# Eight resident pieces for the modulation product, row tiles shared between GpSimd and VectorE, and later places for side work in a projection front

### What is the reference?

```python
mod = c @ w_ada[l] + b_ada[l]
shift, scale, gate = jnp.split(mod, 3, axis=-1)
h = rmsnorm(x, g_norm[l]) * (1.0 + scale[:, None, :]) + shift[:, None, :]
proj = h @ w_in[l]
q, k, v, f_logit, z_a, u, z_b, g_a, g_b = jnp.split(proj, offsets, axis=-1)
log_f = jax.nn.log_sigmoid((f_logit + b_f[l]).astype(jnp.float32))
y_a = forgetting_attention(q.reshape(hs), k.reshape(hs), v.reshape(hs), log_f)
y_a = y_a.reshape(Bsz, S, FOX_WIDTH) * jax.nn.silu(z_a)
y_b = s5_ssm(u, a_re[l], a_im[l], log_dt[l], b_re[l], b_im[l], c_re[l], c_im[l], d_skip[l])
y_b = jax.nn.gelu(y_b)
y_b = y_b * jax.nn.sigmoid(y_b @ w_glu[l] + b_glu[l])
y_b = y_b * jax.nn.silu(z_b)
merged = jax.nn.sigmoid(g_a) * (y_a @ w_up_a[l]) + jax.nn.sigmoid(g_b) * (y_b @ w_up_b[l])
x = x + gate[:, None, :] * (merged @ w_out[l])
return rmsnorm(x, g_final)
```

### Which lines change?

The product `c @ w_ada` has `c` as the stationary and `w_ada` as the moving operand; its result is four rows of 512, which ScalarE and VectorE copy to SBUF and 16 small matmuls turn into columns. Its eight pieces have a buffer each (four in `uT`, and `hT[1]`, `wq`, `wk`, `w32`), so none waits for a product. `x` of block 0 is issued from ScalarE's queue; the transposes of the S5 matrix `c` move from ahead of the product into units 2 to 5. Rows 2 and 3 of each block are scaled by VectorE, rows 0 and 1 stay with GpSimd. Block 0 is evicted by ScalarE alone. The transposes of the next block, the squares, the roots and the loads of `x` get places of their own at later units; the PE part of the side work P/Q/m comes four units behind P, where it was two; f and g come two and three units later. In the second stage the late weights are issued one at a time, one every second group from group 4 to 24, where they came in three bursts at groups 4, 8 and 12.

```diff
     for key in W.uses:
         if key[0] == "G":
             W.by[key] = "D"
+        elif key[1] == 0:
+            W.by[key] = "A"
         else:
             W.by[key] = "AD"[turn % 2]
             turn += 1
...
+        if s >= 2:
+            W.dve[at + 3 + (s == 2)].append(("root", s))
+        t = W.turn[s - 1]
+        for k in range(4):
+            W.pe[first(s - 1) + t[k]].append(("turn", s, k))
+            (W.dve if k % 2 else W.act)[first(s - 1) + t[k] + 1].append(("turned", s, k))
+
     for g in range(32):
-        t = 6 + (9 * g) // 2
+        t = 10 + (9 * g) // 2
         W.dve[t].append(("P", g))
         W.dve[t + 1].append(("Q", g))
-        W.pe[t + 2].append(("m", g))
-        W.act[t + 3].append(("m", g))
-        W.dve[t + 3].append(("m", g))
-        W.sp[t + 4].append(("m", g))
+        W.pe[t + 4].append(("m", g))
+        W.act[t + 5].append(("m", g))
+        W.dve[t + 5].append(("m", g))
+        W.sp[t + 6].append(("m", g))
     for b in range(16):
         t = 153 + (21 * b) // 5
         W.dve[t].append(("t", b))
         W.act[t + 2].append(("t", b))
         W.sp[t + 3].append(("t", b))
+    for sl in range(4):
+        W.pe[sl + 2].append(("c", sl))
+        W.dve[sl + 3].append(("c", sl))
     for q in range(4):
         t = W.at[("G", q + 1, q)]
         if q < 3:
     for ch in range(NCH):
         t = W.at[("V", 2 * ch + 1, 3)]
         W.act[t + 1].append(("f", ch))
-        W.pe[t + 2].append(("f", ch))
-        W.dve[t + 3].append(("f", ch))
-        W.pe[t + 4].append(("g", ch))
-        W.dve[t + 5].append(("g", ch))
-        W.sp[t + 6].append(("g", ch))
+        W.pe[t + 4].append(("f", ch))
+        W.dve[t + 5].append(("f", ch))
+        W.pe[t + 7].append(("g", ch))
+        W.dve[t + 8].append(("g", ch))
+        W.sp[min(t + 9, n - 1)].append(("g", ch))
     for half in range(2):
         for fc in range(4):
             W.sp[W.at[("u", 8 * half + 7, fc)] + 1].append(("u", half, fc))
     for s in range(2, NS):
 
-        W.sp[max(first(s - 2) - 1, 0)].append(("x", s))
+        W.sp[6 if s == 2 else first(1) + 7 if s == 3 else first(s - 2) + 2].append(("x", s))
     return W
 
 
...
         ada = [uT[:, i].rearrange("p e n -> p (e n)").bitcast(F32) for i in range(4)]
+        ada += [w[:].rearrange("p k n -> p (k n)").bitcast(F32) for w in (hT[1], wq, wk)] + [w32[:].rearrange("p k n -> p (k n)")]
+
+        mod_row = [w[0:1].rearrange("p f n -> p (f n)").bitcast(F32) for w in Ks]
...
-        wi = w32[:].rearrange("p k n -> p (k n)")[:, 0:NE * 32].bitcast(I32).rearrange("p (k g) -> p k g", k=NE)
+        wi = gate_bc[:, 0:NE * 32].bitcast(I32).rearrange("p (k g) -> p k g", k=NE)
...
         pmq = pma[:, 0:256]
+        prow = [PF[0][0:1], PF[1][0:1], PF[2][0:1], misc[0:1]]
...
-                for t in range(4):
+                for t in XT:
                     if s >= 1:
-                        sp.wait_ge(s_hn, 4 * (s - 1) + t + 1)
+                        sp.wait_ge(s_hnp if t < 2 else s_hnd, 2 * (s - 1) + t % 2 + 1)
...
+            sp.dma_start(out=cT_s[:], in_=K.cT).then_inc(s_cT, 16)
+            sp.dma_start(out=lam_in, in_=K.s5_lam.rearrange("g a d p -> g (a d p)")).then_inc(s_s5a, 16)
             sp.dma_start(out=K.id_f[:], in_=K.ident_f).then_inc(s_s5a, 16)
-            sp.dma_start(out=lam_in, in_=K.s5_lam.rearrange("g a d p -> g (a d p)")).then_inc(s_s5a, 16)
-            sp.dma_start(out=dt_[:], in_=K.s5_ldt).then_inc(s_s5a, 16)
-            sp.dma_start(out=c_in, in_=K.s5_c.rearrange("(s q) a d p -> q s (a d p)", q=128)).then_inc(s_s5a, 16)
-            sp.dma_start(out=K.id_b[:], in_=K.ident_b).then_inc(s_idb, 16)
-            x_in(0)
-            for dst, src in ((cT_s, K.cT), (bada_s, K.bada_col), (gn_s, K.gn_col)):
+            for kc in range(8):
+                sp.dma_start(out=ada[kc], in_=K.w_ada[kc * 128:(kc + 1) * 128, 0:2048]).then_inc(s_adw[kc], 16)
+            for dst, src in ((bada_s, K.bada_col), (gn_s, K.gn_col)):
                 sp.dma_start(out=dst[:], in_=src).then_inc(s_small, 16)
-            for kc in range(8):
-                if kc >= 4:
-                    sp.wait_ge(s_ada, kc - 3)
-                sp.dma_start(out=ada[kc % 4], in_=K.w_ada[kc * 128:(kc + 1) * 128, 0:2048]).then_inc(s_adw[kc % 4], 16)
+            sp.dma_start(out=K.first[:], in_=K.first_in).then_inc(s_fst, 16)
             x_in(1)
-            for dst, src in ((K.first, K.first_in), (K.tri, K.tri_in), (K.perm, K.perm_in), (K.msk, K.msk_in)):
+            for dst, src in ((K.tri, K.tri_in), (K.perm, K.perm_in), (K.msk, K.msk_in)):
                 sp.dma_start(out=dst[:], in_=src).then_inc(s_cst, 16)
+            sp.dma_start(out=c_in, in_=K.s5_c.rearrange("(s q) a d p -> q s (a d p)", q=128)).then_inc(s_cin, 16)
             sp.dma_start(out=bf_s[:], in_=K.bf_rep.rearrange("p (h t) -> p h t", h=8)).then_inc(s_bf, 16)
             for dst, src in ((Bn, K.s5_b), (Bs, K.s5_bs), (Dcol, K.s5_d), (tmask, K.tmask), (pid, K.pid), (nv, K.nvec)):
                 sp.dma_start(out=dst[:], in_=src).then_inc(s_s5b, 16)
-            sp.wait_ge(s_arg, 4)
+            sp.wait_ge(s_ada, 8)
             sp.dma_start(out=w32[:], in_=K.w_ada[:, 2048:2304].rearrange("(kc p) n -> p kc n", p=128)).then_inc(s_w32, 16)
             sp.dma_start(out=bg_s[:], in_=K.bgate_rep[:, 0:256]).then_inc(s_bg, 16)
...
-                for t in range(4):
+                for t in range(2):
                     pool.tensor_scalar(out=hn[s % 2][:, t, :], in0=xt[:, t, :], scalar1=rstd[s % 2][:, t:t + 1], scalar2=None,
-                                       op0=ALU.mult).then_inc(s_hn, 1)
+                                       op0=ALU.mult).then_inc(s_hnp, 1)
...
             norm(0)
-            pool.wait_ge(s_ada, 4)
             weight(wv, C_V, 512, s_wv)
             weight(wf, C_F, 8, s_wv)
+            pool.wait_ge(s_ada, 7)
             weight(wk, C_K, 512, s_wk)
             norm(1)
             weight(wq, C_Q, 512, s_wq)
                     pool.wait_ge(s_hTa, 2 * (s + 1))
                     pool.wait_ge(s_hTd, 2 * (s + 1))
                     pool.dma_start(out=K.hT_d[s // 2], in_=h_t[:]).then_inc(s_hst, 16)
+                if s == 1:
+                    norm(2)
                 both_evicted(pool, ("V", s, 3))
                 pool.dma_start(out=K.V_d[:, :, s * 4:s * 4 + 4, :].rearrange("h p t e -> p h t e"), in_=Vs[s % 2][:]).then_inc(s_vst[s % 2], 16)
-                if s + 2 < NS:
+                if 1 <= s and s + 2 < NS:
                     norm(s + 2)
                 both_evicted(pool, ("K", s, 3))
...
             def ada_piece(kc):
-                pe.wait_ge(s_adw[kc % 4], 16 * (kc // 4 + 1))
-                for col in range(16):
-                    mm = pe.matmul(PF[2][:, col:col + 1], lhsT=ada[kc % 4][:, col * 128:(col + 1) * 128], rhs=cT_s[:, kc:kc + 1],
-                                   start=(kc == 0 and col == 0), stop=(kc == 7 and col == 15))
+                pe.wait_ge(s_adw[kc], 16)
+                for j in range(4):
+                    mm = pe.matmul(prow[j], lhsT=cT_s[:, kc:kc + 1], rhs=ada[kc][:, j * 512:(j + 1) * 512], start=(kc == 0), stop=(kc == 7))
                 mm.then_inc(s_ada, 1)
 
             def side(key):
                 kind = key[0]
-                if kind == "m":
+                if kind == "turn":
+                    turn(*key[1:])
+                elif kind == "c":
+                    sl = key[1]
+                    if sl == 0:
+                        pe.wait_ge(s_cst, 48)
+                        pe.wait_ge(s_cin, 16)
+                    else:
+                        pe.wait_ge(s_tpc, 2 * sl + 2)
+                    for part in range(2):
+                        mm = pe.transpose(out=(pma, pmd)[part][:, 0:128], in_=c_in[:, sl, part * 128:(part + 1) * 128], identity=K.id_f[:])
...
-            pe.wait_ge(s_s5a, 16 * 4)
-            n = 0
+            pe.wait_ge(s_s5a, 32)
             for which in range(2):
...
+                pe.transpose(out=(pma, pmd)[which][:, 0:32], in_=lam_in[:, which * 128:(which + 1) * 128], identity=K.id_f[0:32, 0:32]).then_inc(s_tp, 1)
+            pe.wait_ge(s_cT, 16)
+            for kc in range(6):
                 ada_piece(kc)
             pe.wait_ge(s_idb, 16)
             turn(0, 0)
             turn(0, 1)
-            for kc in range(4, 8):
+            for kc in range(6, 8):
                 ada_piece(kc)
+            pe.wait_ge(s_tpc, 2)
+            pe.wait_ge(s_cst0, 1)
+            pe.wait_ge(s_rowa, 2)
+            pe.wait_ge(s_rowd, 2)
+            for col in range(16):
+                mm = pe.matmul(pmd[:, col:col + 1], lhsT=mod_row[col // 8][:, col % 8 * 128:(col % 8 + 1) * 128], rhs=K.cst[0:1, 1:2],
+                               start=True, stop=True)
+            mm.then_inc(s_col, 1)
             turn(0, 2)
             turn(0, 3)
-            pe.wait_ge(s_cst, 64)
             pe.wait_ge(s_wu, 16)
             pe.wait_ge(s_mod, 1)
...
```

(190 more changed lines are left out.)

3 lines of the change are left out of this document (removed).

### Where does the old version spend its time?

One profiled execution on the slowest core, in us unless ns is written; L12 is line 12 of the kernel. 1 busy time (PEld: TensorE's weight loads), 2 busy tenths in 40 slices (PEclk: granted clock), 3 DMA queues, 4 the chain that ended last, 5 costly groups with the idle time before them and its releaser, 6 DMA issues.

```text
span 2359.4 us, 50815 instructions; the slowest of 8 cores (2335.3 to 2359.4 us)
## 1 busy us (share of the span) xinstructions
PE 2054.7 (87%) x17618; PEld 1147.0 (49%) x17618; DVE 1063.3 (45%) x1901; ACT 1510.2 (64%) x1931; POOL 403.7 (17%) x397
## 2 busy tenths in 40 slices
PE   5688877887796787899979999998999999999997
PEld 5544433343344554555545555554555544444443
DVE  4365666666662444466642111212111246565663
ACT  2143434345645777799979999998999953323332
POOL 2242252434411211121120000001000011011100
PEclk9898999999896888899999999999999999999998
DMA  7845459644565867755644222225222232033310
GB/s 198 175 132 160 121 137 246 181 137 150 155 191 146 193 147 172 191 165 154 170 130 131 79 85 76 76 82 167 75 75 79 81 122 85 34 98 108 108 72 36
DMA packets 169718, 301.96 MB, mean 128 GB/s; under 512 B 24200, under 2 KB 102440, under 8 KB 166248
## 3 DMA queue, kind: packets, MB, share of 16 engines
q1 hardware_dynamic: 127616, 171.63, 25.3%
q0 software_dynamic: 41856, 127.06, 20.0%
HBM read 227.12 MB, written 85.20 MB: 132 GB/s over the span
## 4 chain that ended last, share of the span: by engine, by line
PE 50%; ACT 7%; DMA 5%; issue 4%; DVE 2%; POOL 0%; SPq 0%; DVEq 0%; ACTq 0%; POOLq 0%
PE a_S L1404 19%; PE a_O L1427 8%; ACT a_pT L1592 5%; PE z_pf L1527 5%; PE a_S L1527 4%; DMA z_hT<-tab_d 3%; PE a_O L1527 2%; PE a_S L1513 2%; PE z_pf L1513 2%; PE z_pf L1498 2%; PE a_S L1498 2%; DMA a_V<-V_d 2%; PE a_O L1498 1%; PE z_pf L1457 1%; PE a_O L1513 1%
## 5 line engine op out<-in xcount | busy, mean ns | idle before, releaser
L1592 ACT ACTIVATE a_pT<-a_S 128x1024 bf16<-128x1024 f32 x1056 | 1030.7, 1025 | 119.5 <-PE a_S L1404 64.4
L1404 PE MATMUL a_S<-a_Q,a_K 70*128 70x512 bf16 (+3 forms) x2304 | 660.6, 371 | 100.5 <-ACT a_pT L1592 54.2
L1427 PEld LDWEIGHTS a_O<-a_V,a_pT 128*128 128x128 bf16 x8448 | 404.8, 99 | 226.7 <-issue 27.3
L1427 PE MATMUL a_O<-a_V,a_pT 128*128 128x65 bf16 x8448 | 441.9, 196 | 0.4 <-ACT a_pT L1592 0.4
L1404 PEld LDWEIGHTS a_S<-a_Q,a_K 70*128 70x128 bf16 x2304 | 176.8, 99 | 282.3 <-issue 221.8
L458 POOL TENSOR_SCALAR p_hn<-p_x,p_rstd 128x1024 bf16<-128x1024 f32 x64 | 190.6, 2989 | 62.5 <-DVE p_rstd L785 62.1
L1365 POOL DMA_DIRECT2D out<-z_x x28 | 15.0, 536 | 959.1 <-DVE z_x L1724 957.4
L1701 DVE SCALAR_TENSOR_TENSOR z_t<-z_th,z_pf 128x512 f32<-128x512 bf16 x56 | 38.5, 687 | 266.4 <-PE z_pf L1513 262.0
L589 PE MATMUL p_pf<-wv,p_hT 128*128 128x512 bf16 x512 | 124.2, 386 | 5.3 <-ACT p_V L644 5.3
L615 PE MATMUL p_pf<-p_hT,wk 128*128 128x512 bf16 x512 | 128.2, 404 | 0.4 <-DVE p_V L768 0.4
L615 PE MATMUL p_pf<-p_hT,wu 128*128 128x512 bf16 x512 | 124.7, 398 | 2.7 <-DVE p_Q L769 1.5
(11 more groups left out here) (310 smaller groups left out, 3077.7 us busy)
## 6 DMA issues: line engine op xcount, KB each, us to landing
a_K<-K_d SPq DMA_DIRECT2D x288, 140.0 KB
a_V<-V_d SPq DMA_DIRECT2D x288, 130.0 KB
p_x<-x SPq DMA_DIRECT2D x64, 512.0 KB, 7.4
z_x<-x POOLq DMA_DIRECT2D x32, 512.0 KB, 10.5
out<-z_x POOLq DMA_DIRECT2D x32, 512.0 KB, 3.5
M_d<-s_M SPq DMA_DIRECT2D x32, 320.0 KB, 5.0
z_mg<-M_d POOLq DMA_DIRECT2D x32, 320.0 KB, 4.4
V_d<-p_V POOLq DMA_DIRECT2D x16, 520.0 KB, 7.2
```

The costliest lines, as they stand in the source:

```text
L1404: mm = pe.matmul(S[a % 2][:, c0:c0 + nq * 128], lhsT=k_t[:, k0:k0 + 128], rhs=q_t[:, i0 * 128:(i0 + nq) * 128], start=(j == 0), stop=(not ...
L1427: mm = pe.matmul(o3[:, i0 + t, :], lhsT=pT[a % 3][:, c0:c0 + 128], rhs=v_t[:, kt - 8 * c, :], start=new, stop=ends)
L1592: act.activation(out=pT[a % 3][:], in_=S[a % 2][:], func=AF.Exp).then_inc(s_exp, 1)
```

### How fast was the old version?

| what | us |
|---|---|
| median of three runs | 2358.88 |
| the profiled execution, its own time | 2360.47 |
| span of its slowest core (7) | 2359.4 |
| spans of the other cores | 2335.3 to 2359.1 |
| busy PE, ACT, DVE, POOL | 2054.7, 1510.2, 1063.3, 403.7 |
| `w_ada` pieces: issued from, over | 9.28, 47.30 |
| PE busy, 200 to 700 us | 409.9, granted clock 0.91 to 0.95 |
| DVE busy, 200 to 700 us | 324.2 |
| PE busy, 700 to 1000 us | 230.4, granted clock 0.81 to 0.86 |
| f32 matmul records of 128x256 in units G (L606) | 14.6 for 64 |
| the last evictions of the front, about | 707 |

### Faster or slower?

The kernel now needs 3.0% less time.

The kernel with the whole change takes 0.9696 of the time before (95% interval 0.9635 to 0.9756). That is about 2287 us against 2359; the two undisturbed runs took 2277.9 and 2292.7 us (two others fell while one or both dies ran at a lower granted clock, and are left out of the ratio).

What follows compares the result with a forecast made beforehand. The front was taken as bound by TensorE's ordered list and what it waits for. Start 23, steady front 40, tail +5 and second stage 7 took 2359 to 2294 us; 2298 was forecast, range 2265 to 2332.

Steps and rivals of the forecast that it cites:

- 4 us taken off the gain: Whole kernel: the terms sum to 2294 us, but 2298 was forecast, as waits give back less than they show.
- The second stage: Second stage: waits for attention's and state-space inputs are 51.7 us; spreading the weights should return perhaps 7 us.
- The start: Start of the front: modulation near 62 us instead of 85.51, 23 us earlier; 23 us counted.
- The price of 3.6 us a piece: Modulation product with moving weights: four products of 512 columns a piece, 3.6 us each, 29 us in all.
- the transfers would set the end: Start: transfers finish near 50 us; last piece, copies, 16 small products and the sum add about 10 us.
- The 18 us stop: Start: the 18.08 us stop is not saved outright; transposes wait for VectorE's table chain of about 21 us.
- The steady front: Front after the start: waits of 43.7, 22.9 and 14.7 us should go; half taken, 40 us, for new waits.
- the prediction had 22: Steady front: VectorE gets about 22 us more work.
- The tail: End of the front before the barrier: later f and g lengthen it by about 5 us.

### Why was the prediction right, and which of its terms were not?

The measured time, 0.9696 of before or about 2287 us, came from two places of nearly equal size: 43.6 us in the front (the barrier at 664.9 us instead of 708.5, medians over the cores) and 41.0 us in the second stage (1599.9 us instead of 1640.9). The prediction had 2298 us, right in direction and near in size, but with 58 us in the front and 7 in the second stage, and 4 us taken off the gain because waits give back less than they show. The front gave 14 us less than forecast and the second stage 34 us more. That the sum came near is in good part luck: two misses went against each other.

*The second stage was expected to give 7 us; this term was mis-sized, it gave 41.* It was priced from PE's waits for transfers, 51.7 us in the first 350 us, of which a seventh was assumed to return. What the bursts cost is not in those rows alone. Behind each burst of two or three large loads (issued from 787.9, 864.3 and 939.1 us on) ScalarE, which runs attention's exponentials and is the fullest engine there, was busy for only 20.7, 19.8 and 28.4 us of the 40 us that begin at 794, 874 and 954 us, where it is otherwise busy for 39; the DMA share was 0.94 to 1.06 in the first half of each hole. The clock granted to PE fell to 0.57, 0.62 and 0.74 in the worst 20 us of the three, in the first nearly down to the 1.2 GHz level, after PE had stood and waited. In the 320 us stretch that begins 20 us behind the barrier ScalarE's waits for PE fell from 63.9 to 21.7 us with the change, 42 us, while PE's waits for transfers fell from 38.4 to 11.0, 27 us: about a third of what the bursts cost is not in the rows of waits for transfers. The lower clock and engines that wait for each other are where it would be; no run separates these. With the weights one at a time and nothing else changed the kernel took 2314 us (ratio 0.9818, second stage 1597.5 us); with the whole change but the bursts put back, ratio 0.9874, second stage 1637.5 us. With the same bursts put later, at groups 12, 18 and 24, the second stage took 1642.5 us. So issuing the weights in bursts is the cause, and neither the place of the bursts nor the front. While a burst ran, GpSimd's queue had 65.8% of the DMA engines and attention's loads 24.4%, and moved their 2.8 MB in 46 us; beside a single weight they moved as much in 26 us. The Trainium skill, "DMA: Bandwidth & Descriptors", section "Queues, rings and completion order", says that each DMA engine takes turns between the queue rows that have work, a packet at a time. The rows agree as far as they go: attention's small loads are slowed beside the weights, not shut out. What no run separates is how much of the cost is this sharing and how much is the order within GpSimd's own queue, where the next group's inputs lie behind the weights (16.7 us of PE's waits before, none after; such inputs landed 11.1 to 14.8 us after their issue in a hole, and 4.1 to 6.5 us beside a single weight).

*The start was expected to give 23 us and gave it, though not by the steps that were forecast.* The modulation came at 62.0 us instead of 85.4 and the first V matmul 24.8 us earlier. The price of 3.6 us a piece with the matrix moving was right: six of the eight pieces took 3.6 to 3.7 us. The step that failed is that the transfers would set the end, near 50 us. On the slowest core they were through at 46 us, but TensorE began the last piece at 54.7 us: in its list the transposes of block 0's rows come between the sixth and the seventh piece, it waited 5.2 us for GpSimd's scaled rows there (3.5 to 5.3 us on the eight cores), and the granted clock was then 0.59 for 7 us, so that the seventh piece took 5.3 us. The transfers came earlier than forecast and the end behind them later, and the two errors met near 62 us. The 18 us stop was to stay, now for VectorE's table chain, and it did, 18.55 us. With the old form of the product and everything else of the change kept, TensorE ran without a break at 6.9 us a piece and the modulation came at 73.5 us. So about half of the 23 us is the moving matrix. The other half is the earlier load of the first piece, which was there at 17.6 us instead of 28.7; the kernel before too never waited for a later piece, so the eight buffers cannot have a share in this half.

*The steady front was expected to give 40 us and gave 18.9; this term was mis-sized.* It took half of three rows of waits, those for Q, for scaled rows and for the forget gate, 81.3 us together; the other half was to cover what stays and what is new. The rows themselves did better than that: Q went from 43.7 to 6.7 us, scaled rows from 22.9 to 12.8 and the forget gate from 14.7 to 7.4, 54 us in all. What was priced too low is the new waits. Those for the gate sums that VectorE makes, which the sum did not have, grew from 13.0 to 34.4 us, and 13.1 us of waits for VectorE's evictions of K came in. PE's waits in the steady front sum to 101.5 us before and 81.3 after; that is the 19 us. VectorE's ordered list is where the new waits arise: it waits for ScalarE's root (11.1 us before, 33.8 after), and what lies behind it in the list, the table arithmetic, the gate sums and an eviction, is late for PE. In the longest such stop, 10.5 us, VectorE had waited 6.1 us for the root, then scaled two row tiles and computed a pair of tables. With all rows scaled by GpSimd the waits for the gate sums were still 32.0 us, so the row scaling on VectorE does not make them. That row scaling also takes 36 us of VectorE (32 row tiles, 1.17 us each), where the prediction had 22; every one of the 32 ran beside a row tile of GpSimd, and they took from 0.75 to 1.61 us.

*The later places do not pay without the shared scaling.* With all rows scaled by GpSimd and the later places kept, the stretch from the first V matmul to the barrier took 610.6 us, against 569.3 with the whole change and 588.2 before; PE's waits for scaled rows were 53.9 us instead of 12.8. So the shared scaling is worth 41 us here, and the rest of the front's change without it is slower than the kernel before by 22. The opposite case was not measured cleanly. With TensorE's side work two and three units earlier the stretch took 650.7 us, but there VectorE's step for the gate sums was left one unit behind the place where TensorE reads them, and 39 us of the 81 are the waits for it. The 32 us for Q are what the trace gives as the worth of the later places, beside 14 us for the forget gate.

*The tail was expected to grow by 5 us and grew by 3.* From the end of PE's last front matmul to the barrier it grew from about 7.5 to 10.6 us on the slowest cores.

### What carries over to other kernels?

Look for holes behind every group of large transfers that are not needed soon, by busy time, granted clock and DMA share in equal stretches, and not by the wait rows alone; issue such transfers one at a time between the small loads that the critical engine lives on. For a vector times a large matrix make the vector stationary and let the matrix move, issue its first loads ahead of everything else, and put nothing between its pieces that waits for another engine. In ordered lists a later place only helps if the producer's own list has nothing in front that waits; after moving places, check for every result that its producer's place still comes ahead of its reader's. Moving work to another engine's list and moving its consumers later should be tried together as well as singly.

### What did the runs show of the hardware?

The same f32 product took PE 6.9 us for each 1 MB piece with 128x128 blocks of the matrix stationary (32 records, one every 0.217 us) and 3.6 to 3.7 us with the matrix moving (8 records, one every 0.455 us). Where PE had stood before a piece, in the first and the seventh, records took up to 1.06 us instead of 0.59, and the piece 5.2 and 5.3 us; the granted clock around the seventh was 0.59, while around the first the profile shows 1.00.

VectorE's table arithmetic is slowed by GpSimd's row scaling, but not each time. In the kernel after, 26 of the 32 operations of 128x512 ran while GpSimd scaled no row; they took 0.48 us, none more than 0.49. Of the six that ran wholly within GpSimd's row scaling, two took 1.25 and 1.31 us and four 0.47 to 0.48. The operations of 128x1024 behind them took 0.73 us on average alone, and 1.38, 1.41 and 1.50 us in the three cases beside GpSimd. The Trainium skill, "SBUF — State Buffer", section "SBUF: two separate sides", says that VectorE in a two-port mode and GpSimd take turns on one shared pair of ports, each for a whole instruction. The two long cases agree with such a wait, the four short ones do not show it, and no run shows in which mode the operations ran. It was no new cost either: in the kernel before, where GpSimd scaled all four row tiles, the six operations of 128x512 beside it took 1.17 us on average. Evictions from PSUM were not slowed: 22 of one kind ran beside it in the kernel before and took 0.69 us on average, as they did alone.
